# Prompt attention: the transposes of a unit's probabilities without the preceding unit's value products in between

## The diff under test

Before, PE transposes only groups 0 and 1 of unit v, then computes the values of unit v - 1, then transposes the other groups of v. Now it transposes all groups of v, and computes the values of v - 1 behind them. No instruction is added or removed, and the orders of DVE, ACT, POOL and SP stay as they were.

```diff
@@ -1751,11 +1751,9 @@
                 if v + 2 < NU:
                     scores(v + 2)
                 if 0 <= v < NU:
-                    turn(v, range(min(2, ngroups[v])))
+                    turn(v, range(ngroups[v]))
                 if v >= 1:
                     values(v - 1)
-                if 0 <= v < NU:
-                    turn(v, range(2, ngroups[v]))
                 if v in task_at:
                     misc(task_at[v])
```

## The program it belongs to

```python
def _fox_attend(q, k, v, fq, fk, pos_q, pos_k):
    s = jnp.einsum('bqhd,bkhd->bhqk', q, k) * ATTN_SCALE
    s = s + (fq.transpose(0, 2, 1)[..., None] - fk.transpose(0, 2, 1)[:, :, None, :])
    p = _masked_softmax(s, pos_k[None, :] <= pos_q[:, None])
    return jnp.einsum('bhqk,bkhd->bqhd', p.astype(v.dtype), v)
```

## Baseline

| | us |
|---|---|
| median of 3 runs | 1583.36 (1582.6 to 1584.66) |
| time of the profiled execution | 1589.73 |
| its span, first to last instruction | 1588.1 |
| PE busy, whole span | 1360.2 (86%) |
| DVE, ACT, POOL busy, whole span | 636.8, 475.6, 301.4 |
| the attention stage's products and transposes | from 676.33 to 920.4 on the span's clock |

### One profiled run, no edit

One profiled execution on the slowest core, in us unless ns is written; L12 is line 12 of the kernel. 1 busy time (PEld: TensorE's weight loads), 2 busy tenths in 40 slices (PEclk: granted clock), 3 DMA queues, 4 the chain that ended last, 5 costly groups with the idle time before them and its releaser, 6 DMA issues. The chain is left out here.

```text
span 1588.1 us, 23156 instructions
## 1 busy us (share of the span) xinstructions
PE 1360.2 (86%) x8727; PEld 1171.4 (74%) x8727; DVE 636.8 (40%) x1616; ACT 475.6 (30%) x868; POOL 301.4 (19%) x406
## 2 busy tenths in 40 slices
PE   4899999999899999778989979789938999999500
PEld 4799999999888999656656646568827888888400
DVE  6122212213223222045776647744542333333268
ACT  4422121232222221145556633310003333432120
POOL 4311150021102000003342100001142322223111
PEclk9799999999999999879999989999967999999855
DMA  7145393263524225480013065622065788888371
GB/s 200 43 124 176 119 238 115 67 169 86 156 77 136 78 70 72 156 225 2 1 40 126 18 234 190 223 93 80 35 178 160 238 259 266 270 264 278 123 291 73
DMA packets 186943, 228.26 MB, mean 144 GB/s; under 512 B 47510, under 2 KB 154902, under 8 KB 185086
## 3 DMA queue, kind: packets, MB, share of 16 engines
q1 hardware_dynamic: 174254, 186.25, 38.4%
q0 software_dynamic: 12592, 40.71, 8.1%
HBM read 167.89 MB, written 60.19 MB: 144 GB/s over the span
## 5 line engine op out<-in xcount | busy, mean ns | idle before, releaser
L1251 PE MATMUL psum<-proj_x_hi,proj_w_hi 128*128 128x362 f32 (+1 forms) x1056 | 358.5, 339 | 10.3 <-DVE proj_w_lo L1373 8.6
L1251 PE MATMUL psum<-proj_x_lo,proj_w_hi 128*128 128x362 f32 (+1 forms) x1056 | 349.8, 331 | 0.0
L1251 PE MATMUL psum<-proj_x_hi,proj_w_lo 128*128 128x362 f32 (+1 forms) x1056 | 349.6, 331 | 0.0
L1251 PEld LDWEIGHTS psum<-proj_x_hi,proj_w_hi 128*128 128x128 f32 x1056 | 202.3, 192 | 15.7 <-DVE proj_w_lo L1373 8.9
L1251 PEld LDWEIGHTS psum<-proj_x_lo,proj_w_hi 128*128 128x128 f32 x1056 | 202.3, 192 | 0.0
L1251 PEld LDWEIGHTS psum<-proj_x_hi,proj_w_lo 128*128 128x128 f32 x1056 | 201.8, 191 | 0.0
L1373 DVE TENSOR_TENSOR proj_w_lo<-proj_w_raw,proj_w_hi 128x1024 fp32r<-128x1024 f32 x44 | 54.2, 1232 | 283.5 <-ACT proj_w_hi L1284 283.4
L1313 ACT ACTIVATE proj_sig<-psum,proj_bias 128x362 f32<-128x362 f32 (+1 forms) x72 | 40.5, 564 | 250.0 <-PE psum L1251 236.2
L2098 PE MATMUL psum<-branches_t,merge_branch_w 128*128 128x362 f32 (+1 forms) x288 | 90.3, 477 | 8.9 <-DMA branches_t<-branch_scratch 8.9
L2552 PE MATMUL psum<-moe_xgt,expert_gate_w 128*128 128x192 f32 x512 | 90.8, 332 | 0.7 <-ACT moe_xgt L2591 0.7
L2552 PEld LDWEIGHTS psum<-moe_xgt,expert_gate_w 128*128 128x128 f32 x512 | 86.7, 194 | 3.3 <-issue 1.1
(11 more groups left out here) (445 smaller groups left out, 2185.7 us busy)
## 6 DMA issues: line engine op xcount, KB each, us to landing
proj_w_raw<-in_w_in SPq DMA_DIRECT2D x43, 512.0 KB, 5.0
expert_gate_w<-in_moe_w_gate SPq DMA_DIRECT2D x16, 1024.0 KB, 8.7
expert_up_w<-in_moe_w_up SPq DMA_DIRECT2D x16, 1024.0 KB, 11.4
expert_down_w<-in_moe_w_down SPq DMA_DIRECT2D x16, 1024.0 KB, 13.4
merge_sig<-gate_scratch SPq DMA_DIRECT2D x24, 544.0 KB, 3.8
gate_scratch<-proj_sig SPq DMA_DIRECT2D x48, 181.0 KB, 1.9
final_pair<-expert_rows SPq DMA_DIRECT2D x8, 1024.0 KB, 11.3
feature_scratch<-proj_feat SPq DMA_DIRECT2D x13, 512.0 KB, 3.0
```

What stands on the lines that cost most here:

```text
L1251: mm = nc.tensor.matmul(k.ps[u % RING][:, 0:w], b[wt][:, x % 2, kk, :], b[xx][:, kk, a0:a0 + w], start=(kk == 0 and i == 0), stop=(kk == K ...
```

## Expected

PE was taken to bound the attention stage (busy 196.15 of 221.00 us). Terms 4.0 + 3.75 + 1.95 + 1.0 - 2.1 - 1.25 - 0.5 - 0.35 = +6.5 us took the median 1583.36 to 1589.9, range 1581.5 to 1597.

## On the chip

Run time stayed within half a per cent, up by 0.45%.

The kernel after takes 1590.21 us (median of 12 runs, 1588.41 to 1594.9), the kernel before beside it 1583.5. The ratio is 1.0045 with an interval from 1.0029 to 1.0062, or +7.1 us (+4.6 to +9.8): slower by more than the 0.2% that a measurement tells from no change. The forecast was 1589.9, which is +6.5.

A forecast was written before the change was run, and what follows sets the result against it.

The forecast's parts named there:

- The stand of 0.31: At 13 units where ACT is free, PE stands 0.31 for the copy group 2 needs: +4.0 us in all.
- u1, u7 and u14: Units transposed at the lower clock, where ACT's copy is over before group 1 is: no cost.
- The late units: In u20, u32, u36, u40, u41, u44 ACT copies group 0 late, so group 2 can't start earlier: +3.75 us.
- Ratio late: At u16 and u25, after an "ml_o" task, PE waits for the late ratio in group 2: +1.95 us.
- DVE late: At u10 and u11 group 3 needs DVE's copy of group 1: 0.5 each, +1.0 us.
- What comes back: Gains: -2.1 (wait in step 8), -1.25 (step 26), -0.5 (start), -0.35 us (last values).
- The start: ACT's exponentials of u3 move ahead; after new stands of u2, u3 and u6, -0.5 us is kept.
- The end: The stage's last values, which waited 0.36 for the ratio's copy, find it done: -0.35 us.
- "no change" rival: Later waits, such as 2.38 at step 36, swallow the stands: -0.2 us, 1583.2; chance 0.25.
- "faster" rival: ACT's head start shrinks all PE waits for ACT; with all gone, -6.5 us, 1576.9; chance 0.10.
- clock rival: New stands cost a low-clock stretch in each of twelve units with four or five groups: 20 us more, 1610; chance 0.05.
- +9.0: By the bank-rotation rule alone, 0.31 at each of 29 units with nothing given back, in us.

The follow-up runs named there:

- the last experiment: New order only in the six steps where ACT is late with group 0 (20, 32, 36, 40, 41, 44), against the kernel before: 1583.44 us, stage +6.27.

## Looking back

### Why the prediction was right

**The stand of 0.31** was right in size and cause. In the kernel after it is 0.24 of idle in each free step at full clock, and 0.31 in step length in six of them (17, 28 to 31 and 33); two banks are its cause, since with the third it turns into a gain of 0.15 and with half of the values in front the wait is gone. PE's wait for the copies rose to 14.2, forecast "about 14". Four sizes were off. Steps 15, 21 and 24 cost 0.50; each ends with an "ml_o" task: in step 21 that is 0.19 more, about half where the ratio is followed by values (0.21 from 809.57 to 809.78) and no longer by the task (0.11), and half in the first products of the task, which now stand behind values (1.03 instead of 0.93). u31's stand was swallowed by the next step's wait for DVE. u37 cost 0.06: its transposes run at the lower clock (881.91, 3.01 us for 14, no wait), so ACT's copy is done in time. That is the reason for which u1, u7 and u14 were put at nothing, and the low-clock stretch of the earlier trace rows lies in that very step; the prediction failed to apply it there. For u7 the term of nothing didn't hold: without the stretch in step 7, its group 2 waits 0.24 for ACT and its group 3 1.43 for DVE (735.04 and 737.12).

**The late units**: 3.95 against 3.75, and 4.06 by themselves. u32 was put at 1.0 and is 1.03 alone, 0.72 behind u31's swallowed stand. The reckoning, that group 2 can't start earlier than ACT's copy and the values come behind it, held in five of the six. In u41 it didn't; the size was right (0.9, measured 0.98) by another cause. PE came there later by what u40 had cost, ACT was free, and the step lost the plain stand and a wait for DVE's copy, as in steps 10 and 11:

```profile
900.62 0.66 PE L1690 MATMUL psum<-const,attn_scores 128*128 128x128 f32 x4 [0.24 <-ACT attn_probs_t L1990]
901.72 0.33 PE L1690 MATMUL psum<-const,attn_ratio 128*128 128x128 f32 x1 [0.45 <-DVE attn_probs_t L1803]
```

u36 (0.4) measured 0.37 in the one trace with two banks and no low-clock stretch near it; the 0.68 of the kernel after has the first 0.8 us of such a stretch in it.

**Ratio late**: 1.95 forecast, 2.27 measured; step 16 shows 0.70 of wait (forecast 0.82) and is 1.32 longer (forecast 1.15, though 0.82 + 0.31 is 1.13); it ends with a task ("ml_t") too. **DVE late**: 1.0 forecast, 1.20 measured; step 10 shows the wait of over 1 us (1.12).

**What comes back**: in step 8 the wait of 2.11 went as forecast, worth 1.98. ACT's view shows its last copy of u7 and the copies into branch_t:

```profile
737.71 0.48 ACT L1990 COPY attn_probs_t<-psum 128x384 f32<-128x384 f32 x1 [1.39 <-PE psum L1690]
...
740.24 0.61 ACT L2011 ACTIVATE branch_t<-psum,attn_norm_col 128x128 f32<-128x128 f32 x2
```

The copies into branch_t begin 0.60 after u10's scores do (739.64), and run beside them; before, they began 2.58 after the scores had started at 744.26. The forecast had ACT done before "ml_t" is transposed (739.28), which is too early, but to be done when the second chunk's turn came was enough. What the forecast left out is the clock: the 2.92 us of values that it put ahead of ACT's copies ran mostly at the lower clock, and the trace after has no such stretch there. By the estimate above, about 1.2 of the 2.57 that steps 6 to 8 gained came with that. Step 26 gave 1.26 (forecast 1.25). The start was mis-sized: 0.5 forecast, 1.06 measured in the kernel after and 0.93 in the one with the early steps alone. ACT's head start in steps 2 and 4 (-0.70 and -0.68) was more than what I kept. The end gave more than 0.35 as well: u45 to the end cost 0.10 instead of 0.58, since the last values also run as one row (1.97) instead of two of 1.09.

**The rivals.** No swallowing: the step-by-step lengths stay added to the end, but for u31's 0.31; the "no change" rival had counted on the 2.38 of step 36 to shrink, and it grew to 2.75. The "faster" rival is right for steps 1 to 8 and wrong behind them; the branch_t waits left in place stayed (1.69, 1.35, and 0.86 became 0.78). The clock rival, a stretch for each unit, didn't come. But the clock did move, in two places: 3.41 us more at the lower clock in step 14 (+1.16) and 6.83 us less in steps 6 and 7. On balance that is one stretch, the most that the forecast allowed, and as two moves it is more. A stretch was also worth less than the 1.7 assumed: 1.16 in step 14, and 1.24 in steps 40 and 41 of the last experiment. The Trainium skill's rule in "Perfetto Trace Analysis", section "Optimizing Tensor Performance", to rotate groups through different PSUM banks, pointed at the right cause: a third bank took the wait from 27 places to 4. By it alone +9.0 was too much. What the Trainium skill tells in "TensorE: Matmul & The Clock Gate", section "A second HAM failure mode: psum-queue depth-cycling", isn't borne out here by stands this short: the clock stays at 1.00 from 857 to 865.

Some misses cancelled. The +1.16 of step 14 and the 1.2 that steps 6 to 8 gained with the clock are two such, neither of them forecast. The mechanism was right; that the total came within 0.7 us is in part luck.

### What to carry to other kernels

Independent work between two groups that share banks isn't filler to be tidied away: see what copies the bank out, and how long the work between covers it. Price such a move unit by unit by who is late (ACT, DVE, the ratio, or nobody), since the same edit gained 3.5 us in the first steps (some of it by the clock) and lost twice that in the others. And look for the resource before the order: with one more bank the order that had lost 7 us lost nothing that could be told, and the kernel was 0.58% faster than before.

### What the hardware showed that I had not expected

Stretches at the lower clock, 3.4, 6.8 or 10.2 us long, come and go from kernel to kernel, also in steps that an edit doesn't touch. In step 14 it was 6.83 us, 3.41 and none behind the same wait of about 1.7 (+1.16, 0 and -1.32 in step length, against before). In step 6 a wait of 1.74 had 6.83 us at the lower clock behind it and a wait of 2.10 had none. Outside such stretches, steps repeat to 0.06 us between kernels with the same banks, where the steps ahead of them have the same order too; so single traces can be compared step by step, as long as the clock's rows are compared first. Why the stretches of steps 6 and 14 have these lengths stays open.
